# Casting loads for the input weights, a second rotation bank, and a quarter of the output projection placed beside mixer B

**Trace summary.** How to read it: one execution, slowest core, us unless ns; L and a number is a source line. 1 busy time by engine, 2 the same in 40 slices (tenths; PEclk the granted TensorE clock), 3 DMA queues, 4 the chain that set the end, 5 groups by cost and what they waited for, 6 DMA issues and landing times.

```text
span 1018.7 us, 23656 instructions; the slowest of 8 cores (995.5 to 1018.7 us)
## 1 busy us (share of the span) xinstructions
PE 814.7 (80%) x7456; PEld 434.5 (43%) x7456; DVE 665.2 (65%) x854; ACT 644.4 (63%) x982; POOL 364.9 (36%) x279
## 2 busy tenths in 40 slices
PE   1757789989898998989996777677667867896997
PEld 1223234334343433434444455555446655642443
DVE  1796279494957849495755568878668886832233
ACT  3537576866676686665758868888898987700000
POOL 1565047263554726355652552222441111100000
PEclk9987789999998999999998768888799997998999
DMA  7797926353552636335238797453668658079797
GB/s 189 194 242 196 206 47 171 100 135 109 125 156 59 161 98 137 107 66 158 73 104 218 184 228 194 128 148 97 165 182 217 177 146 196 3 233 316 223 309 240
DMA packets 178809, 163.95 MB, mean 161 GB/s; under 512 B 121344, under 2 KB 152064, under 8 KB 178176
## 3 DMA queue, kind: packets, MB, share of 16 engines
q1 hardware_dynamic: 156224, 116.24, 46.5%
q10 hardware_dynamic: 16032, 26.26, 7.5%
q0 software_dynamic: 6432, 19.93, 7.2%
HBM read 108.90 MB, written 48.23 MB: 154 GB/s over the span
## 4 chain that ended last, share of the span: by engine, by line
PE 35%; ACT 21%; issue 16%; DVE 13%; DMA 10%; ACTq 1%; POOL 1%; DVEq 1%; SPq 1%; POOLq 0%
PE pj_ps L265 16%; ACT Pb L885 6%; PE st_ps L1105 5%; PE ol_ps L1105 5%; DMA MTs<-Mx 4%; ACT junk L321 3%; PE ol_ps L820 3%; ACT qc L342 3%; DVE tot L941 2%; ACT sq L338 2%; DMA wst<-w_in 2%; DMA mt<-MTs 2%; DVE Pb L921 2%; DVE tb L456 2%; DVE acc L932 2%
## 5 line engine op out<-in xcount | busy, mean ns | idle before, releaser
L265 PE MATMUL pj_ps<-xsT,w 128*128 128x512 bf16 x1344 | 318.4, 393 | 6.3 <-DVE vst L471 2.7
L885 ACT ACTIVATE Pb<-st_ps 128x1024 bf16<-128x1024 f32 (+1 forms) x236 | 225.6, 1011 | 37.8 <-PE st_ps L759 36.6
L531 POOL TENSOR_TENSOR tc<-ta,tb 128x512 f32<-128x512 f32 x104 | 133.5, 1284 | 215.0 <-DVE tb L456 214.9
L820 PE MATMUL ol_ps<-Pb,V 128*64 128x128 bf16 (+1 forms) x1616 | 156.0, 254 | 61.6 <-DVE M L951 34.0
L265 PEld LDWEIGHTS pj_ps<-xsT,w 128*128 128x128 bf16 x1344 | 131.4, 100 | 170.8 <-issue 28.3
L448 DVE SCALAR_TENSOR_TENSOR ta<-pj_ps,gv,cosb 128x512 f32<-128x512 f32 x104 | 77.1, 741 | 133.2 <-ACT qc L342 133.2
L820 PE MATMUL ol_ps<-Pb,ones_sb 128*64 128x128 bf16 (+1 forms) x1616 | 153.2, 251 | 5.0 <-issue 5.0
L463 DVE TENSOR_TENSOR o<-tc,rinv 128x512 bf16<-128x512 f32 x104 | 143.4, 1389 | 0.9 <-ACT rinv L353 0.9
L921 DVE TENSOR_TENSOR Pb<-Pb,mask_b 128x1024 bf16<-128x1024 bf16 (+1 forms) x172 | 117.2, 701 | 39.4 <-ACT Pb L885 38.8
L820 PEld LDWEIGHTS ol_ps<-Pb,V 128*64 128x64 bf16 x1616 | 98.3, 120 | 101.0 <-issue 95.2
L759 PE MATMUL st_ps<-Qc,Kc 64*128 64x128 bf16 (+1 forms) x1616 | 108.4, 252 | 33.0 <-ACT Pb L885 31.4
(11 more groups left out here) (53 smaller groups left out, 916.9 us busy)
## 6 DMA issues: line engine op xcount, KB each, us to landing
x<-x SPq DMA_DIRECT2D x128, 128.0 KB, 5.0
out<-acc ACTq DMA_DIRECT2D x128, 128.0 KB, 4.7
xt<-x SPq DMA_DIRECT2D x120, 128.0 KB, 3.6
wst<-w_in POOLq DMA_DIRECT2D x26, 512.0 KB, 6.7
QTs<-o SPq DMA_DIRECT2D x64, 128.0 KB, 3.3
GTs<-g ACTq DMA_DIRECT2D x64, 128.0 KB, 2.5
Qc<-QTs SPq DMA_DIRECT2D x16, 512.0 KB, 7.7
Gc<-GTs SPq DMA_DIRECT2D x16, 512.0 KB, 5.9
```

Of the source, the lines that this page charges most:

```text
L265: i = e.matmul(pj(g)[:], lhsT=w16[:, dc, col:col + 128], rhs=xsT[n % 2][:, dc, :], start=(dc == 0), stop=(dc == 7))
L531: e.tensor_tensor(out=tc[cs][:], in0=ta[cs][:], in1=tb[cs][:], op=ALU.add).then_inc(s_tc, 1)
L820: i = e.matmul(at(ol[p, t, :]), lhsT=ones_sb[:] if t else v[h], rhs=pb[:, h, col:col + width], start=begin, stop=J.last and col + width == ...
L885: e.activation(out=Pb[k % NP][:, :, J.col0:], in_=st_ps[k % 2][:, :, J.col0:], func=AF.Exp).then_inc(s_exp, 1)
```

**Starting point.**

| | value |
|---|---|
| time, median of 3 | 1018.47 us (1018.3 to 1019.42) |
| the profiled execution's own time / its span | 1020.31 us / 1018.7 us (slowest core; cores 995.5 to 1018.7) |
| busy: TensorE, VectorE, ScalarE, GpSimd | 814.7, 665.2, 644.4, 364.9 us |
| granted TensorE clock, mean of the slowest core | 0.925 |
| rotation matmuls (line 277): idle before them | 40.8 us, 38.5 of it for VectorE's tb (line 456) |
| DMA | 163.95 MB, mean 161 GB/s |

**Task.**

```python
# per core: x (4096, 1024) f32; w_in (1024, 3328); w_out (1024, 1024); head size 64
def layer(x):
    h = rmsnorm(x, norm_gain)                       # mean square over 1024, times the gain
    q_a, k_a, v_a, g_a, q_b, k_b, v_b, g_b = split(h @ w_in)   # widths 512 128 128 512 512 512 512 512
    q_a, k_a, q_b, k_b = (rope(rmsnorm(t, head_gain), pos) for t in (q_a, k_a, q_b, k_b))
    o_a = banded_attention(q_a, k_a, v_a, 127, sinks)          # mixer A: 8 heads, 2 KV heads, last 128 keys
    o_b = dilated_attention(q_b, k_b, v_b)   # mixer B: 8 heads, (window, dilation) (128,1) (512,4) (2048,16),
                                             # merged by their softmax denominators
    mixed = concat(o_a * silu(g_a), o_b * silu(g_b))           # (4096, 1024)
    return x + mixed @ w_out
```

**Modification.** The gain is no longer put on the weights: it multiplies x, from a copy spread over 128 partitions. Each block of 256 weight columns is one GpSimd DMA from float32 to the bf16 tile, all issued at the start. The V tile of mixer A uses one of the four `pj_ps` banks in turn, and its own bank becomes a second bank for the rotation. In the attention's second half, in each of the 16 token groups of mixer B (`HOSTS`), TensorE computes half a tile (512 columns) of the output projection, 4 + 4 matmuls after two jobs of the group, in the pair of output banks that the group does not use; VectorE adds it to x in place, and GpSimd issues the stores. So tiles 0 to 7 of 32 are done there, and `output` starts at tile 8.

```diff
-NXT, NCH, NSO, NSG, NPJ, NWS, NKP = 4, 5, 6, 4, 4, 4, 2
+NXT, NCH, NSO, NSG, NPJ, NKP = 4, 5, 6, 4, 4, 2
...
-        ms_ps=[ps(f"ms_ps{i}", [128, TB]) for i in range(2)], rot_ps=ps("rot_ps", [128, TB]),
-        va_ps=ps("va_ps", [128, 4, 128]))
+        ms_ps=[ps(f"ms_ps{i}", [128, TB]) for i in range(2)], rot_ps=[ps(f"rot_ps{i}", [128, TB]) for i in range(2)])
...
             if n == 0:
-                wait_scaled(e, 2 * wblock(col) + 1)
+                e.wait_ge(d_w[wblock(col)], 16)
...
-            if k >= 1:
-                e.wait_ge(s_tb, k)
-            e.matmul(rot_ps[:], lhsT=rmat_sb[:], rhs=qc16[k % NCH][:], start=True, stop=True).then_inc(s_rot, 1)
+            if k >= 2:
+                e.wait_ge(s_tb, k - 1)
+            e.matmul(rot_ps[k % 2][:], lhsT=rmat_sb[:], rhs=qc16[k % NCH][:], start=True, stop=True).then_inc(s_rot, 1)
...
-        def project_va(n):
-            if n >= 1:
-                e.wait_ge(s_va, n)
+        def project_va(n, g):
+            wait_pj_free(e, g)
             for j in range(4):
                 for dc in range(8):
-                    i = e.matmul(va_ps[:, j, :], lhsT=xsT[n % 2][:, dc, j * 128:(j + 1) * 128],
+                    i = e.matmul(pj(g)[:, 128 * j:128 * j + 128], lhsT=xsT[n % 2][:, dc, j * 128:(j + 1) * 128],
...
     # VectorE
-        def scale_weights(h):
...
-            e.tensor_scalar(out=xs16[k % 4][:], in0=xt[k % NXT][:], scalar1=rstd[:, k:k + 1], scalar2=None,
-                            op0=ALU.mult).then_inc(s_xs16, 1)
+            e.scalar_tensor_tensor(out=xs16[k % 4][:], in0=xt[k % NXT][:], scalar=rstd[:, k:k + 1], in1=gainb[:],
+                                   op0=ALU.mult, op1=ALU.mult).then_inc(s_xs16, 1)
...
     # GpSimd
-        for h in range(10):
-            if h == 2:
+        for b, c in enumerate(WCOLS):
+            if b == 1:
                 e.wait_ge(d_xt[1], 64)
-            load_weights(h)
+            e.dma_start(out=w16[:, :, c:c + 256], in_=w_view[:, :, c:c + 256]).then_inc(d_w[b], 16)
...
     # SyncE, block 0
-                    e.wait_ge(s_pj, i + 1)
+                    e.wait_ge(d_w[2 + i - 3], 16)
                     load_x(4 + i - 3)
...
+HOSTS = [G for G in GROUPS_OUT if G.w and G.c >= 4 and G.kind == "tok"]
+NPIECE = len(HOSTS)
+PIECE = {G.last - 2 + part: (q, part) for q, G in enumerate(HOSTS) for part in range(2)}
...
     # attend, TensorE: values(k)
             if J.first:
                 wait_banks_free(e, J.group)
+
+                if J.group and GROUPS_OUT[J.group - 1] in HOSTS:
+                    e.wait_ge(s_xa, HOSTS.index(GROUPS_OUT[J.group - 1]) + 1)
...
+        def piece(q, part, g):
+
+            t = q // 2
+            n, j = t // 4, t % 4
+            if part == 0:
+                wait_banks_free(e, g + 1)
+                e.wait_ge(d_mt[n % 2], 16 * (n // 2 + 1))
+                if q == 0:
+                    e.wait_ge(d_wo, 8 * 16)
+            for cc in range(4 * part, 4 * part + 4):
+                i = e.matmul(ol_ps[(g + 1) % 2][:, 0, :], lhsT=mt[n % 2][:, cc, 128 * j:128 * j + 128],
+                             rhs=wo16[:, cc, 512 * (q % 2):512 * (q % 2) + 512], start=(cc == 0), stop=(cc == 7))
+            if part == 1:
+                i.then_inc(s_pc, 1)
+
         for k in range(NJ + LAG):
             if k < NJ:
                 scores(k)
             if k >= LAG:
                 values(k - LAG)
+            if k - LAG in PIECE:
+                piece(*PIECE[k - LAG], JOBS[k - LAG].group)
...
     # attend, VectorE
+        def add_x(q, g):
+            t, half = q // 2, q % 2
+            e.wait_ge(s_pc, q + 1)
+            e.wait_ge(d_x3[t % NX], 64 * (t // NX + 1))
+            rows = x3[t % NX][:, 512 * half:512 * half + 512]
+            e.tensor_tensor(out=rows, in0=ol_ps[(g + 1) % 2][:, 0, :], in1=rows, op=ALU.add).then_inc(s_xa, 1)
...
+            if PIECE.get(k - LAG, (0, 0))[1] == 1:
+                add_x(PIECE[k - LAG][0], JOBS[k - LAG].group)
...
     # attend, GpSimd, ahead of a group's gate product
+            if G in HOSTS and HOSTS.index(G) % 2:
+                t = HOSTS.index(G) // 2
+                e.wait_ge(s_xa, 2 * t + 2)
+                for a in range(NA):
+                    e.dma_start(out=ov[t // 4][t % 4][a], in_=x3[t % NX][32 * a:32 * a + 32, :]).then_inc(d_xo[t % NX], 16)
...
     # attend, SyncE, after unit u's loads
+            if u == 11:
+                mt_view = T["MTs"].rearrange("c p t -> p c t")
+                for n in range(2):
+                    mixed(e, n)
+                    e.dma_start(out=mt[n][:], in_=mt_view[:, :, n * TB:(n + 1) * TB]).then_inc(d_mt[n], 16)
+                for t in range(NX):
+                    load_x(t)
+            if u >= 14:
+                for t in (2 * u - 24, 2 * u - 23):
+                    load_x(t)
...
     # output, SyncE
         def load_mt(n):
+            e.wait_ge(s_pc, 8 * (n - 1))
             A["mixed"](e, n)
-            if n >= 2:
-                e.wait_ge(s_op, 4 * (n - 1))
...
-        load_mt(0)
-        for k in range(NX):
+        load_mt(2)
+        load_mt(3)
+        for k in range(T0, NT):
             load_x(k)
```

More of the change, by code:

```diff
@@ L58 @@
 NG = len(GROUPS) // NTB
-PJ_GROUPS = [_g for _g in GROUPS if _g[1] != "va"]
 def build_nc():
@@ L68, in build_nc @@
     w_out = dt("w_out", [D, D], F32, "ExternalInput")
-    gain_pc = dt("gain_pc", [128, 8], F32, "ExternalInput")
+    gain_b = dt("gain_b", [128, D], F32, "ExternalInput")
     gvec = dt("gvec", [128, 4], F32, "ExternalInput")
@@ L101, in build_nc @@
         d_wo = sem("d_wo")
-        P = project(nc, sem, sems, dict(x=x, w_in=w_in, gain_pc=gain_pc, gvec=gvec, cosT=cosT, sinT=sinT, bones=bones,
+        P = project(nc, sem, sems, dict(x=x, w_in=w_in, gain_b=gain_b, gvec=gvec, cosT=cosT, sinT=sinT, bones=bones,
                                         rmat=rmat, ident=ident, QTs=QTs, KTs=KTs, GTs=GTs, VAs=VAs, VBs=VBs), PB)
-        A = attend(nc, sem, sems, dict(masks=masks, sinks_rep=sinks_rep, w_out=w_out, QTs=QTs, KTs=KTs, GTs=GTs,
-                                       VAs=VAs, VBs=VBs, MTs=MTs), AB, P, d_wo)
-        O = output(nc, sem, sems, dict(x=x, MTs=MTs, out=out), OB, A, d_wo)
+        OS = dict(d_mt=sems("d_mt", 2), d_x3=sems("d_x3", NX), d_o3=sems("d_o3", 4), s_op=sem("s_op"), s_o3=sem("s_o3"),
+                  d_xo=sems("d_xo", NX), s_pc=sem("s_pc"), s_xa=sem("s_xa"))
+        AB.update(mt=OB["mt"], x3=OB["x3"])
+        A = attend(nc, sem, sems, dict(x=x, out=out, masks=masks, sinks_rep=sinks_rep, w_out=w_out, QTs=QTs, KTs=KTs, GTs=GTs,
+                                       VAs=VAs, VBs=VBs, MTs=MTs), AB, P, OS, d_wo)
+        O = output(nc, sem, sems, dict(x=x, MTs=MTs, out=out), OB, A, OS, d_wo)
         def tensor(e):
@@ L150, in projection_buffers @@
     return dict(
-        w16=sb("w16", [128, 8, E_IN], BF16), gain_sb=sb("gain_sb", [128, 8], F32), gv=sb("gv", [128, 4], F32),
+        w16=sb("w16", [128, 8, E_IN], BF16), gainb=sb("gainb", [128, D], F32), gv=sb("gv", [128, 4], F32),
         bones_sb=sb("bones_sb", [128, 128], BF16), rmat_sb=sb("rmat_sb", [128, 128], BF16),
         ident_sb=sb("ident_sb", [128, 128], BF16),
-        wst=[sb(f"wst{i}", [128, 4, 256], F32) for i in range(NWS)],
         xt=[sb(f"xt{i}", [128, D], F32) for i in range(NXT)],
@@ L212, in wait_pj_free @@
     def wait_pj_free(e, g):
-        x = PJ_GROUPS.index(GROUPS[g])
-        if x < NPJ:
+        if g < NPJ:
             return
-        n, kind, i = PJ_GROUPS[x - NPJ]
+        n, kind, i = GROUPS[g - NPJ]
         if kind == "qk":
@@ L221, in wait_pj_free @@
             e.wait_ge(s_vb, n * 4 + i + 1)
+        elif kind == "va":
+            e.wait_ge(s_va, n + 1)
         else:
@@ L225, in pj @@
     def pj(g):
-        return pj_ps[PJ_GROUPS.index(GROUPS[g]) % NPJ]
+        return pj_ps[g % NPJ]
     def wait_xsT(e, n):
@@ L281, in project_vb @@
             if n == 0:
-                wait_scaled(e, 2 * wblock(C_VB + 256) + 1)
+                e.wait_ge(d_w[wblock(C_VB)], 16)
+                e.wait_ge(d_w[wblock(C_VB + 256)], 16)
             for dc in range(8):
@@ L308, in tensor @@
             elif kind == "va":
-                project_va(n)
+                project_va(n, g)
             else:
@@ L334, in square_and_copy @@
             if k == 0:
-                e.wait_ge(d_const, 5 * 16)
+                e.wait_ge(d_const, 3 * 16)
             if k >= NCH:
@@ L370, in keep_turned @@
             e.activation(out=xsT[0][:, :, j * 128:(j + 1) * 128], in_=tr_ps[j][:], func=AF.Copy).then_inc(s_x0, 1)
-        def scale_weights(h):
[L374 to L383, removed]
+        e.dma_start(out=ident_sb[:], in_=T["ident"]).then_inc(d_ident, 16)
+        e.dma_start(out=gainb[:], in_=T["gain_b"]).then_inc(d_gain, 16)
         for k in (2, 3):
@@ L399, in scalar @@
                     squares(i - 4)
[L400 to L403, removed]
             elif kind == "gate":
@@ L416, in vector @@
     def vector(e):
```

(74 more changed lines are left out.)

36 lines of the change are left out of this document (11 added, 25 removed).

**After the run.** Change in run time: -2.7%.

The changed kernel takes 992.47 us (median of 4, 990.36 to 1007.21) against 1018.94 us of the kernel before on the same chip (1018.3 to 1020.47): ratio 0.9731, 95% interval 0.9698 to 0.9764, so 2.7% faster, 26.5 us by the medians. The run of 1007.21 us, in which the cores of one die had a lower granted clock than the others, is left out of the ratio; the median of the other three is 990.39 us. The forecast was 983 us, in a range of 962 to 1004 us. The profiled execution took 990.39 us.

The account below looks back on a forecast made before the run. The prediction saw three places with different limits: VectorE in the first block, VectorE's work per chunk in the remaining projection, and TensorE's idle time for moved output tiles. 10 + 8 + 17 = 35 us gave 983 us, range 962 to 1004.

Parts of the forecast that it names:

- First block: Start of the projection: with weight scaling gone, about half of VectorE's 21.0 us should come off, 10 us.
- Rest of the projection: Projection between 110 and 450 us: a second rotation bank lets TensorE run one chunk further, 8 us.
- The end: Output projection: eight of 32 tiles leave and the 8.2 us wait for the mt load goes, 36 us saved.
- The moved tiles: Mixer B, second half: 28 us of pieces against about 32 us of idle TensorE, 19 us growth, 17 us net gain.
- the next group's wait for the addition: Mixer B, second half: next group's first value product waits for x's addition, queued behind a mask; within the 19 us growth.
- The DMA load: Mixer B, second half: x, mt and stores join DMA engines already 0.75 busy; within the 19 us growth.

**Why the time was right and the sum was not.**

The kernel was forecast to go from 1018.5 to 983 us by 35 us, and it went down by 26.5 us to 992.47 us. Direction and range were right, the latter by luck: the projection gained 16.3 us more than the 18 forecast, and moving the output tiles came out 24.5 us worse than forecast. **The main cause of the measured gain is the projection alone**: with the projection of the changed kernel and the attention and output projection of the kernel before, the time was 985.97 us. The beginning up to the end of block 0 fell from 122.7 to 103.0 us, blocks 1 to 7 from 408.8 to 394.2 us, together 34.3 us, and the moved output tiles gave 7.5 us of it back.

**First block, 10 us forecast, 19.7 us measured; the reason was wrong.** The prediction held VectorE, the fullest engine there with 21.0 us of weight scaling, for the limit, and took half of that work as the gain. With 72 operations of that kind put back on VectorE and nothing waiting for them, block 0 ended at 106.8 us, only 3.8 us later. So VectorE's time was not the limit, and what is left is the staging. Before, GpSimd waited 24.0 us in block 0 (core 4) for a buffer to be scaled before it could ask for the next weights; and ScalarE, which the prediction counted with 13.3 us of work and then left out of the sum, stood 9.9 us at a scaling whose weights had not landed, with TensorE waiting 9.6 us behind it. Now all 13 loads are asked for by 27 us and TensorE waits 5.5 us for the one that brings mixer B's V weights. That the cast may ride on the load agrees with the Trainium skill, DMA: Bandwidth & Descriptors, section "SWDGE vs HWDGE vs iDMA", which ties a cast during a transfer to DMAs issued from GpSimd; here those 13 loads are GpSimd's, and took 27.5 us to land in the median. That the staging is the cause is read from these waits and from what VectorE's work was not worth; how much of the 19.7 us is the four buffers, how much ScalarE's scaling and how much the order of loading was not separated.

**Rest of the projection, 8 us forecast, 14.6 us measured; right mechanism, wrong size.** The term took VectorE's own work per chunk as a floor that leaves little to a second rotation bank. With the wait of a single bank put back, blocks 1 to 7 took 419.1 us against 394.2 us, so the bank is worth 24.9 us (22 to 25 us, as other runs with both banks took up to 397.0 us). The rest of the change costs 10.3 us there when nothing hides it (419.1 against 408.8 us). VectorE is busy 7.3 us longer in these blocks (286.42 to 293.70 us), as the scaling of x takes 1.83 instead of 1.45 us a tile with the gain as an operand more, 9.3 us over 24 tiles, in part given back by its other operations. The V tile's turn in the four product banks left hardly a wait in the trace (1.5 us). Neither was put back alone.

**The end, 36 us forecast, 32.3 us measured.** Eight tiles at 28.3 us per eight and the wait for the mt load went as said, and the remaining tiles run back to back. But the 8.2 us of that wait were those of the slowest core, where the median core waited about 5.5 us, and the last moved piece puts the first matmul of the output 2.5 us later behind the last exponential.

**The moved tiles, 19 us of growth forecast, 39.8 us measured; this step failed.** The forecast was a net gain of 17 us, and the move lost 7.5 us. It failed in two places.

- *12.6 us in mixer A of the second half*, which the prediction didn't look at. The two mt loads and the sixteen x loads for the pieces stood in SyncE's queue ahead of K and Q of the first mixer B unit; their issue took 1.0 + 12.2 us, and TensorE waited 12.5 us once. With these loads issued behind that unit's own loads, the stage took 53.2 instead of 65.5 us, and mixer B 156.4 instead of 153.4 us. The order in the queue was at fault and not the bytes.
- *27.2 us in mixer B.* The prediction set 28 us of matmuls against 32 us of idle TensorE and counted 19 us of growth, for the gaps that don't fit, the next group's wait for the addition and the DMA load together. But the idle time was not used up at all: in the median over the cores TensorE was busy 25.5 us longer and idle 30.8 us instead of 29.9. The pieces bring dependences of their own. With 2 of the 8 matmuls in each piece the stage still took 146.2 us, though at a lower granted clock (0.91 against 0.98), so that the six left out are worth between 7 and 15 us of the growth (an estimate, with TensorE's 110.5 us of busy time there scaled by the two clocks). The bank pair that the group does not use is free only once VectorE has read the group before out of it, and TensorE, in its own order, stands in front of the piece (18.0 us on the slowest core) with the next scores behind it, for which ScalarE waits 35.7 us instead of 8.4 us. With the first four matmuls of a piece placed one job later, so that all eight come in one burst, that wait was gone, the stage took 145.1 us and the kernel 982.48 us.

That these waits can't just be dropped is the Trainium skill's point in PSUM — Partial Sum Buffer, section "PSUM bank collisions raise a hardware error": two engines at one bank in the same quadrant at once raise an error and mostly leave wrong data, so a bank is guarded by semaphore. No run here shows such a collision; what the runs show is the price of the hand-over.

The DMA load, which the prediction feared as well, is hardly seen: the DMA share in mixer B was 0.57 after and 0.61 before on the slowest cores, and TensorE waited 1.8 us for V. With the loads for the pieces moved into this stage the share rose to 0.68, and the stage took 3.0 us more.

What stays open: of the 27.2 us in mixer B, 8.3 us go with the piece's place and 7.2 us with six of its eight matmuls, or up to 15 us by the estimate above. Whether these two overlap, and how the rest divides between the remaining matmuls, VectorE's 16 additions (0.68 us each), its mask products, 7.5 us longer in total where they overlap GpSimd's instructions, and the next group's wait for the addition, wasn't separated. Nor was a kernel with both the later loads and the later pieces tried.

**What to carry to other kernels.**

Idle time of an engine in a stage is room for other work only if that work asks for nothing at the moment it stands in the queue: look at what it waits for (a bank, a read by another engine) and at what stands behind it in the same in-order queue. A prefetch for later work is also a delay for what is issued behind it; issuing 16 loads of 128 KB took 12 us here, and moving them past the urgent loads was one line. Where an experiment takes work away, the granted clock of the stage can differ too, here 0.91 against 0.98, so it is compared before the times. When a staging buffer disappears, ask which chain of load, wait and next load goes with it, since its length can matter more than the work of the engine that did the scaling.

**What was not expected.**

- One bank more for a matmul whose reader is VectorE was worth 24.9 us in seven blocks, though TensorE's busy time there stayed at 368 us: it is more than the 19.7 us of block 0 or the 7.5 us that moving the tiles lost.
- A quarter of the matmuls left nearly three quarters of the cost, 20.0 of 27.2 us of growth in mixer B; part of that is the granted clock, 0.91 there against 0.98.
- VectorE took 72 operations more in block 0, and the block ended 3.8 us later in the median over the cores.
